# A hybrid decoder block on eight cores: merges spread over whole intervals with two importance buffers, and the last merge mixed with 17 gate/up pairs

## What was changed

- Lane B of chunks 0 and 1 mixes compressed and window steps, and chunk 0 takes four banks instead of three.
- The merge of chunk G stretches to the second transposition slot of chunk G+1, where the next merge starts; atoms of two matmuls weigh 2 and transposes weigh 6 in the spacing. An output atom waits for its own pair of mixed rows, not for all.
- There are two importance buffers, so a chunk's importance is started while the one before may still be ranked.
- The down-projection weights are cast from float32 to bfloat16 into a DRAM scratch from chunk 3 on, in 11 pieces, and loaded from there by SyncE's queue from slot tail+14 on.
- From slot tail+6 to tail+39 each slot has one half of a gate/up pair: pairs 0 to 16 of the first group, in banks 0 to 3, with their Silu and multiply.

```diff
@@ -1073,7 +1073,13 @@
                     left[(C, br, st["j"], g)] = left.get((C, br, st["j"], g), 0) + 1
-    B = Lane([st for C in range(NG) for st in parts[C][0] + parts[C][1]], lambda C, i: 5 + i % 3 if C < 2 else 5)
+    by_j = []
+    for C, gap in ((0, 3), (1, 2)):
+        cmp_, win = parts[C][0], parts[C][1]
+        for j in range(4):
+            by_j += [cmp_[j]] + (win[gap * j:gap * j + gap] if j < 3 else win[3 * gap:])
+    B = Lane(by_j + [st for C in range(2, NG) for st in parts[C][0] + parts[C][1]],
+             lambda C, i: 4 + i % 4 if C == 0 else 5 + i % 3 if C == 1 else 5)
     A = Lane([st for C in range(NG) for st in parts[C][2]], lambda C, i: 4 + i % 2 if C == NG - 1 else 4)
@@ -1236,7 +1242,7 @@
         if G + 1 < NG:
-            a, b = info[G]["yb1"] - 1, info[G + 1]["end"] + 4
+            a, b = info[G]["yb1"] - 1, info[G + 1]["yb1"] + 1
             if G == 0:
@@ -1254,10 +1260,11 @@
         low = a
+        size = [6 if at[0] == "t" else 2 for at in atoms]
         for x, at in enumerate(atoms):
...
                 low = info[G]["yb1"] + 2
-            n = max(a + x * w // len(atoms), low)
+            n = max(a + sum(size[:x]) * w // sum(size), low)
             if at[0] == "o":
@@ -1282,7 +1289,7 @@
     ca = Carver(c.angs[:].bitcast(BF16), 4096)
-    imp = ca.t(F32, 4, 2, 64)
+    imp = [ca.t(F32, 4, 2, 64)]
     selb = ca.t(BF16, 4, 2, 64)
@@ -1306,6 +1313,7 @@
     ss = [cv.t(F32, 4) for _ in range(4)]
+    imp.append(cv.t(F32, 4, 2, 64))
     wo_ld = sem("mwo_ld")
@@ -1351,8 +1359,11 @@
     wo_at = [info[1]["selw"] + 4 + 4 * i for i in range(4)]
-    wd_at = [info["tail"] + 2 + 4 * i for i in range(6)]
-    c.mhTc_v, c.mh_st, c.mhT_st = hTc_v, h_st, hT_st
+    wd_at = [info[3]["first"] + 25 * i for i in range(11)]
+    c.mhTc_v, c.mh_st, c.mhT_st, c.my_pe = hTc_v, h_st, hT_st, y_pe
+    gu_at = {info["tail"] + 6 + x: divmod(x, 2) for x in range(2 * c.NJ)}
+    gu_done = {n: J for n, (J, i) in gu_at.items() if i == 1}
+    wdl_at = {info["tail"] + 14 + 2 * q: q for q in range(11)}
 
@@ -1381,17 +1392,13 @@
             if n in wd_at:
-                if n == wd_at[0]:
-                    h.wait_ge(pv_pe, len(chains))
-                h.wait_ge(gt_pe, 16 * (NG - 1) + 2 * wd_at.index(n))
-                c.load_wd(h, wd_at.index(n))
+                c.cast_wd(h, wd_at.index(n))
             for C in range(NG):
                 if n == info[C]["first"]:
-                    if C:
-                        wait_pos(h, top_v, 32 * C)
+                    wait_pos(h, top_v, 32 * (C - 1))
                     h.wait_ge(btab_ld[C % 2], 16 * (C // 2 + 1))
                     for g in range(2):
-                        h.tensor_copy(out=imp[:, :, g, :], in_=btab[C % 2]).then_inc(imp0_p, 1)
+                        h.tensor_copy(out=imp[C % 2][:, :, g, :], in_=btab[C % 2]).then_inc(imp0_p, 1)
                 if n == info[C]["win"] and 1 <= C and C + 1 < NG:
@@ -1408,7 +1415,7 @@
                     wait_pos(h, imp_p, ch["ncmp"])
-                    h.tensor_tensor(out=imp[:, :, g, 1:64], in0=imp[:, :, g, 1:64], in1=tmi[ch["ncmp"] % 2][:, :, 1:64], op=ALU.add).then_inc(imp_p, 1)
+                    h.tensor_tensor(out=imp[C % 2][:, :, g, 1:64], in0=imp[C % 2][:, :, g, 1:64], in1=tmi[ch["ncmp"] % 2][:, :, 1:64], op=ALU.add).then_inc(imp_p, 1)
                 else:
@@ -1459,7 +1466,11 @@
         for n in range(ns_all):
-            if n == info["tail"] + 6:
+            if n - 1 in gu_done:
+                c.next_wr(h, gu_done[n - 1] + 4)
+            if n in wdl_at:
+                c.load_wd(h, wdl_at[n])
+            if n == info["tail"] - 6:
                 h.wait_ge(pv_pe, len(chains))
@@ -1612,12 +1623,14 @@
                                 h.wait_ge(tan_a, 16 * (G + 1))
-                                h.wait_ge(mix_v, 8 * (G + 1))
-                            h.wait_ge(mul_v, 16 * (G + 1))
+                            else:
+                                h.wait_ge(mul_v, 16 * (G + 1))
                         else:
...
                                 h.wait_ge(hTc_v, 4 * G + 1)
+                    if x == 0 and y == 0:
+                        h.wait_ge(mix_v, 8 * G + 2 * q + 2)
                     for dc in (2 * q, 2 * q + 1):
@@ -1632,6 +1645,11 @@
                     ins.then_inc(tr_pe, 1)
+            if n in gu_at:
+                J, i = gu_at[n]
+                if (J, i) == (0, 0):
+                    h.wait_ge(ex_a, max(s["e"] for s in steps if s["kind"] == "exp") + 1)
+                c.gate_up(h, J, i)
 
@@ -1644,6 +1662,8 @@
                     h.copy(out=hT[x % 2], in_=bkb(6 + x % 2)[:, 0:1024].rearrange("p (a b) -> p a b", a=8))._wait_ge(tr_pe, t + 1).then_inc(hTc_v, 1)
+            if n - 1 in gu_done:
+                c.silu(h, gu_done[n - 1])
             if n >= ns or steps[n]["kind"] != "exp":
@@ -1723,7 +1743,7 @@
                 qs, g = divmod(i, 2)
-                iv = imp[:, qs, g, :]
+                iv = imp[C % 2][:, qs, g, :]
                 v0 = 32 * C + 4 * i
@@ -1762,6 +1782,8 @@
                     xsn(4 * G + 3)
+            if n - 2 in gu_done:
+                c.act(h, gu_done[n - 2])
 
@@ -1775,8 +1797,8 @@
     actT = cv.t(BF16, 22, 512)
+    sgl = [cv.t(F32, 512) for _ in range(2)]
     hr = [cv.t(F32, D) for _ in range(3)]
-    sgl = [cv.t(F32, 512) for _ in range(2)]
     junk = cv.t(BF16, D)
@@ -1796,8 +1818,15 @@
 
+    wdc_ld = sem("fwdc_ld")
+
+    def cast_wd(h, q):
+        h.dma_start(out=c.wd_s[q], in_=c.wd_d[:, 2 * q:2 * q + 2, :]).then_inc(wdc_ld, 16)
+
     def load_wd(h, q):
-        h.dma_start(out=Wd[:, 2 * q:2 * q + 2, :], in_=c.wd_d[:, 2 * q:2 * q + 2, :]).then_inc(wd_ld, 16)
+        if q == 0:
+            h.wait_ge(wdc_ld, 11 * 16)
+        h.dma_start(out=Wd[:, 2 * q:2 * q + 2, :], in_=c.wd_s[q]).then_inc(wd_ld, 16)
 
@@ -1809,12 +1838,36 @@
 
-    c.load_wd, c.ffn_first_loads = load_wd, first_loads
+    def gu_bank(J, i):
+        return bk((4 if J >= 22 else 0) + 2 * (J % 2) + i)
+
+    def gate_up(h, J, i):
+        if i == 0:
+            if J % 22 == 0:
+                h.wait_ge(hT_ld[J // 22 % 2], 16 * (J // 44 + 1))
+            h.wait_ge(wr_ld[J % 4], 16 * (J // 4 + 1))
+            wait_pos(h, act_v, J - 1)
+        for k in range(8):
+            ins = h.matmul(gu_bank(J, i), wr[J % 4][:, i, k, :], hT[J // 22 % 2][:, :, k, :], start=k == 0, stop=k == 7, skip_group_check=True)
+        if i == 1:
+            ins.then_inc(gu_pe, 1)
+
+    def silu(h, J):
+        wait_pos(h, act_v, J - 1)
+        h.activation(out=sgl[J % 2], in_=gu_bank(J, 0), func=AF.Silu)._wait_ge(gu_pe, J + 1).then_inc(silu_a, 1)
+
+    def act(h, J):
+        h.tensor_tensor(out=actT[:, J % 22, :], in0=sgl[J % 2], in1=gu_bank(J, 1), op=ALU.mult)._wait_ge(silu_a, J + 1).then_inc(act_v, 1)
+
+    def next_wr(h, J):
+        h.wait_ge(gu_pe, J - 3)
+        load_wr(h, J)
+
+    c.cast_wd, c.load_wd, c.ffn_first_loads = cast_wd, load_wd, first_loads
+    c.gate_up, c.silu, c.act, c.next_wr = gate_up, silu, act, next_wr
+    NJ = c.NJ
 
     def gpsimd(h):
-        for q in range(6, 11):
-            h.wait_ge(gu_pe, 1 + 3 * (q - 6))
-            load_wd(h, q)
         for t in range(NT):
@@ -1830,9 +1883,10 @@
                 J = 22 * G + j
-                if J >= 4:
-                    h.wait_ge(gu_pe, J - 3)
-                    load_wr(h, J)
+                if J >= NJ + 4:
+                    next_wr(h, J)
+                if J == 18:
+                    h.wait_ge(c.my_pe, 16 * NG)
                 if j == 4 and G + 1 < NG:
@@ -1846,17 +1900,14 @@
         for G in range(NG):
-            h.wait_ge(hT_ld[G % 2], 16 * (G // 2 + 1))
             for j in range(22):
                 J = 22 * G + j
-                h.wait_ge(wr_ld[J % 4], 16 * (J // 4 + 1))
-                if J == 1:
+                if J < NJ:
+                    continue
+                if J == 23:
                     h.wait_ge(c.mhTc_v, 4 * NG)
-                wait_pos(h, act_v, J - 1)
-                for i in range(2):
-                    for k in range(8):
-                        ins = h.matmul(bk(4 + 2 * (j % 2) + i), wr[J % 4][:, i, k, :], hT[G % 2][:, :, k, :], start=k == 0, stop=k == 7, skip_group_check=True)
-                ins.then_inc(gu_pe, 1)
+                gate_up(h, J, 0)
+                gate_up(h, J, 1)
             if G == 0:
@@ -1864,7 +1915,7 @@
                     if qs == 0:
-                        h.wait_ge(act_v, 22 * G + part[-1] + 1)
+                        h.wait_ge(act_v, max(22 * G + part[-1] + 1, 21))
                     for n2 in range(2):
@@ -1872,9 +1923,8 @@
     def scalar(h):
-        for J in range(22 * NG):
-            wait_pos(h, act_v, J - 1)
-            h.activation(out=sgl[J % 2], in_=bk(4 + 2 * (J % 2)), func=AF.Silu)._wait_ge(gu_pe, J + 1).then_inc(silu_a, 1)
+        for J in range(NJ, 22 * NG):
+            silu(h, J)
 
@@ -1889,7 +1939,8 @@
                     wait_pos(h, dn_pe, 4 * G)
```

(5 more changed lines are left out.)

## The computation

```python
def hybrid_mixer(u, ...):
    ...
    y_a = differential_attention(dq, dk, dv, lam)
    y_a = rms_norm(y_a, diff_subln_g) * (1.0 - lam_init)
    y_a = y_a.reshape(B, S, A_WIDTH) @ w_branch_a
    ...
    o_c, o_s, o_w = nsa_attention(nq, k_cmp, v_cmp, k_sel, kv(vs_), k_win, kv(vw_))
    g = jax.nn.sigmoid(ngate.astype(jnp.float32)).reshape(B, S, 3, NSA_HEADS, 1).astype(u.dtype)
    y_b = g[:, :, 0] * o_c + g[:, :, 1] * o_s + g[:, :, 2] * o_w
    y_b = y_b.reshape(B, S, B_WIDTH) @ w_branch_b
    mg = jax.nn.sigmoid(mgate.astype(jnp.float32)).reshape(B, S, 2, D_MODEL).astype(u.dtype)
    return (mg[:, :, 0] * y_a + mg[:, :, 1] * y_b) @ w_out

def swiglu(u, w_gate, w_up, w_down):
    return (jax.nn.silu(u @ w_gate) * (u @ w_up)) @ w_down

def reference(x, ...):
    ...
        u = rms_norm(h, attn_norm_g[layer])
        h = h + hybrid_mixer(u, ...)
        u = rms_norm(h, ffn_norm_g[layer])
        h = h + swiglu(u, w_gate[layer], w_up[layer], w_down[layer])
    return rms_norm(h, final_norm_g)
```

## Baseline

| | us |
|---|---|
| time before, median of 3 runs | 3026.79 (3023.05 to 3382.1) |
| the profiled execution | 3025.76 |
| its span on the slowest core | 3024.2 |
| spans of the eight cores | 3011.9 to 3024.2 |
| busy: TensorE (PE), ScalarE (ACT), VectorE (DVE), GpSimd (POOL) | 2769.5, 1647.3, 1355.7, 630.2 |
| granted TensorE clock, mean of the core | 0.978 |

### Its profile

One profiled execution on the slowest core, in us unless ns is written; L12 is line 12 of the kernel. 1 busy time (PEld: TensorE's weight loads), 2 busy tenths in 40 slices (PEclk: granted clock), 3 DMA queues, 4 the chain that ended last, 5 costly groups with the idle time before them and its releaser, 6 DMA issues.

```text
span 3024.2 us, 62732 instructions; the slowest of 8 cores (3011.9 to 3024.2 us)
## 1 busy us (share of the span) xinstructions
PE 2769.5 (92%) x23267; PEld 1547.2 (51%) x23526; DVE 1355.7 (45%) x3547; ACT 1647.3 (54%) x2130; POOL 630.2 (21%) x986
## 2 busy tenths in 40 slices
PE   6998899989996889899999999978999999999997
PEld 3556666666554445555555555533444444444443
DVE  6664444545976676555553443223222222222222
ACT  4649999997664656678787889941110110110110
POOL 5651111112223443332322222011000000000000
PEclk9999999999998899999999999989999999999998
DMA  7426334132213342323232222255543343443441
GB/s 178 141 76 84 73 72 69 23 66 55 79 62 93 73 143 83 136 103 103 102 94 85 88 81 85 92 171 164 160 175 131 140 169 132 145 166 134 147 146 64
DMA packets 93750, 331.15 MB, mean 110 GB/s; under 512 B 16305, under 2 KB 26802, under 8 KB 87986
## 3 DMA queue, kind: packets, MB, share of 16 engines
q1 hardware_dynamic: 80098, 271.19, 26.0%
q0 software_dynamic: 13360, 55.94, 9.6%
HBM read 307.53 MB, written 76.55 MB: 127 GB/s over the span
## 4 chain that ended last, share of the span: by engine, by line
PE 72%; ACT 10%; DVE 8%; issue 8%; DMA 2%; POOL 0%; DVEq 0%; ACTq 0%; POOLq 0%; SPq 0%
PE pair L1858 20%; PE pair L1870 10%; ACT arena L579 7%; PE pair L1595 6%; PE pair L1555 6%; PE pair L1577 5%; PE pair L458 5%; PE pair L844 5%; PE pair L1605 3%; PE pair L1622 3%; PE pair L520 2%; ACT arena L1658 2%; PE pair L488 2%; PE pair L1550 2%; DMA arena<-wm_s 1%
## 5 line engine op out<-in xcount | busy, mean ns | idle before, releaser
L1658 ACT ACTIVATE arena<-pair 128x1024 bf16<-128x1024 f32 (+2 forms) x744 | 735.5, 1008 | 236.2 <-PE pair L1555 109.9
L1858 PE MATMUL pair<-arena 128*128 128x512 bf16 x2816 | 610.0, 379 | 0.0
L1877 ACT ACTIVATE arena<-pair 128x512 f32<-128x512 f32 x176 | 105.1, 597 | 767.8 <-PE pair L1858 767.8
L579 ACT ACTIVATE arena<-pair 128x1024 bf16<-128x1024 f32 (+1 forms) x544 | 489.4, 1110 | 16.7 <-PE pair L488 16.5
L1858 PEld LDWEIGHTS pair<-arena 128*128 128x128 bf16 x2816 | 275.8, 98 | 332.7 <-issue 1.1
L1577 PEld LDWEIGHTS pair<-arena 128*128 128x128 bf16 x5808 | 280.0, 99 | 188.6 <-issue 71.4
L1577 PE MATMUL pair<-arena 128*128 128x65 bf16 (+1 forms) x5808 | 313.4, 198 | 43.9 <-DVE arena L1691 25.1
L1555 PE MATMUL pair<-arena 128*128 128x512 bf16 (+3 forms) x1103 | 311.8, 366 | 21.9 <-ACT arena L1658 16.8
L1892 DVE TENSOR_TENSOR arena<-arena,pair 128x512 bf16<-128x512 f32 x176 | 121.0, 687 | 465.4 <-ACT arena L1877 465.4
L1870 PE MATMUL pair<-arena 128*128 128x512 bf16 x1376 | 302.2, 379 | 1.7
L520 PE MATMUL pair<-arena 128*128 128x129 bf16 x4224 | 292.9, 221 | 10.3 <-DVE arena L670 5.0
(11 more groups left out here) (179 smaller groups left out, 3059.5 us busy)
## 6 DMA issues: line engine op xcount, KB each, us to landing
arena<-wgu_s SPq DMA_DIRECT2D x176, 512.0 KB, 4.2
arena<-wm_s SPq DMA_DIRECT2D x64, 768.0 KB, 4.3
arena<-x SPq DMA_DIRECT2D x64, 512.0 KB, 5.1
arena<-xTn_s SPq DMA_DIRECT2D x16, 1024.0 KB, 5.5
h_s<-arena SPq DMA_DIRECT2D x32, 512.0 KB, 2.8
arena<-h_s SPq DMA_DIRECT2D x32, 512.0 KB, 5.1
y<-arena POOLq DMA_DIRECT2D x32, 512.0 KB, 3.3
wgu_s<-w_gu POOLq DMA_DIRECT2D x22, 512.0 KB, 6.5
```

The source lines that it names most:

```text
L579: h.activation(out=pbuf[n % NP].rearrange("p (s q) -> p s q", s=2)[:, :, 0:w], in_=src.rearrange("p (s q) -> p s q", s=2)[:, :, 0:w], func ...
L1658: h.activation(out=dst, in_=src, func=AF.Exp, scale=0.125)._wait_ge(qk_pe, s["e"] + 1).then_inc(ex_a, 1)
L1858: ins = h.matmul(bk(4 + 2 * (j % 2) + i), wr[J % 4][:, i, k, :], hT[G % 2][:, :, k, :], start=k == 0, stop=k == 7, skip_group_check=True)
```

## Forecast, written ahead of the run

TensorE was taken as the engine the end waits for in the last merge, but starved. Gains of 23 us there and 21 us in the attention, less 6 us for Silu/Tanh, gave 38 us off 3027: 2989 us, range 2966 to 3012.

## Measured

Change in run time: -0.95%.

| | before | after |
|---|---|---|
| undisturbed runs, us | 3023.05, 3025.73, 3026.79 | 2996.05, 2996.91, 2998.22 |
| ratio, 95% interval | | 0.9905 (0.9891 to 0.9920) |
| last yb transposition, us after the first exponential (cores 4 to 7) | 1068.1 | 1053.4 |
| from there to the Silu of pair 21 (cores 4 to 7) | 171.7 | 157.6 |
| from there to the end | 855.7 | 855.7 |

The kernel is 0.95% faster, some 29 us.

The account below looks back on a forecast made before the run.

Parts of the forecast that it names:

- the verdict (within 2%): Whole kernel: time within 2% of the 3027 us before, chance 0.84; faster by over 2% 0.12, slower 0.04.
- 23 - 6 = 17 us: Last merge: 23 us gained by filled idle time and a held-up clock, less 6 us for Silu alternating with Tanh.
- 17 gate/up pairs between the last merge's matmuls: Last merge: pairs fill TensorE's 19 us idle and hold the clock up, about 4.5 us more; taken as 23 us.
- the last merge's weights come late because of the casting loads of the down weights: Last merge: casting loads share the DMA engines with the merge weights; no size of its own.
- Tanh and Silu in turn would delay TensorE by 6 us: Last merge, ScalarE: some 16 alternations each delay TensorE a third to half a microsecond, 5 to 8 us, taken as 6.
- The strongest way to the other side: Rival: about 32 exposed table loads (41 us), spread merges delaying softmax as much as they fill; 3045 us, no chance given.
- spread merges of chunks 0 to 6 would fill the waits for readouts and top-k (21 us): Attention: merge matmuls fill waits of 25.1 us for readouts and 6.5 us for top-k; two thirds of 32 us.
- the second importance buffer lets work start without the top-k: Attention: the next chunk's compressed steps start without the top-k; part of the 21 us, no size of its own.

## Afterwards

### Why the prediction was right or wrong

The forecast was 2989 us (2966 to 3012); measured were 2996 to 2998 us. The direction held and so did the verdict (within 2%), and the gain was 29 us where 38 us were forecast. The reasons behind it were largely wrong, and that the sum came out near is in part luck: in the last merge 23 - 6 = 17 us were forecast, with the gate/up pairs filling the idle time and table functions taking some back, and neither had an effect that can be measured, while the moved casting loads, which had no term of their own, brought the measured 14.1 us; in the attention 21 us were forecast from waits that in fact rose, and 14.7 us came.

In what follows the attention ends with the last copy of the transposed attention output (yb), and the tail goes from there to the 22nd Silu of the feed-forward part, both as medians of cores 4 to 7.

- **That 17 gate/up pairs between the last merge's matmuls would fill TensorE's idle time (main part of 23 us): wrong.** With the pairs taken out and all else kept the kernel took 2998.2 us, the same as with them, and the tail 157.8 us against 157.6 us. The pairs filled the merge's own small waits (6.1 us), but TensorE then waited 4.7 us for the pairs' weights and 8.8 us for the merge's (7.5 us without pairs). With seven eighths of the bytes left out of the first group's gate/up weights and of the down weights, the kernel took 2983.0 us with the pairs and 2988.7 us without: the idle time was there for want of bytes, and the pairs need bytes early.
- **That the last merge's weights come late because of the casting loads of the down weights: right, and all of the tail's gain.** With the pairs out, putting the casting loads back took the tail from 157.8 to 171.7 us, the length before (on the median of all eight cores from 158.5 to 168.8 us), and the kernel from 2998.2 to 3005.5 us. The wait for merge weights, 19.9 us before, was counted as idle time that pairs would fill, where moving one kind of load removed more than half of it. Whether it was that the new loads cost the DMA engines less or that they start 25 us after the merge weights and not 8 us ahead of them, no run separates. The attention was 3.3 us longer with the early casts than without, a likely cost that the sum didn't have.
- **That Tanh and Silu in turn would delay TensorE by 6 us: wrong.** Between 1968 and 2122 us, 16 Tanh and 21 Silu ran with one table load of 1.3 us, and no wait of TensorE in the tail ends with either. The strongest way to the other side (41 us of table loads) fell with it. The Trainium skill, page "ScalarE: Activation LUTs", section "Table sets: the hidden batching unit", says that a load is due at a change of set, not of function, and has tanh in more than one set. The trace agrees: Tanh ran beside Exp without a load all through the attention, and beside Silu after the one load.
- **That spread merges of chunks 0 to 6 would fill the waits for readouts and top-k (21 us): wrong mechanism, size 14.7 us.** Those waits rose: TensorE's products with the values waited 49.4 us for readouts and masks on core 4 where it was 41.5 us, and the top-k wait went from 6.5 to 8.7 us. What fell was a term that the sum didn't have, the waits inside the merges, from 23.0 to 5.8 us: the steps of a merge stand wider apart, a transpose gets three times the room of two matmuls, and an output step waits for its own pair of mixed rows only, so results are ready when TensorE comes to them. With the merges of chunks 0 to 6 alone put back, these waits were 23.0 us again and the kernel took 3010.6 us, 13.7 us more than 2996.9 us.
- **That the second importance buffer lets work start without the top-k: right, for GpSimd.** Added to the kernel with the changed tail alone, it took away one wait of 6.7 us for a mask and brought the first yb transposition forward by 4.3 us, of which 2.4 us lasted. The new order of the compressed and window steps in chunks 0 and 1 brought 1.8 us in the first chunk, of which 0.2 us lasted; with it undone the kernel took 3001.9 us, which the intervals don't separate from the changed one.

The main cause of the measured outcome, then, is that the merges of chunks 0 to 6 were spread (their end, their spacing and their waits): undone, that costs 11.7 us of the attention (1065.1 against 1053.4 us) and 13.7 us of the kernel's 29 us. Beside it stands that the casting loads were moved out of the last merge: undone, with the pairs out, that costs 13.9 us of the tail and 7.3 us of the kernel, and the changed tail alone, with the attention of before, brought some 14 us (3013.2 us). The importance buffer and the order of steps make up a few microseconds, and the pairs bring none that can be measured.

Open are four things. The net of the spread merges in TensorE's idle time is 9.4 us (93.2 us undone, 83.8 us with them), as the waits for readouts and masks rose by 9.8 us; what makes up the rest of the 11.7 us isn't shown. Their gain stands by the fourth yb transposition and doesn't grow after it (the trace shows more waits for readouts and masks in the next stretch, 7.7 us for 3.9 us, but no run isolated this). Which of the three edits of the merges brings how much was not measured. And no run tells the cheaper loads from the later ones.

### What to carry to other kernels

Before filling idle time with other work, ask what the wait is for: if it ends with a DMA while the DMA engines are full, work that brings its own loads moves the wait. Look instead for loads that can go elsewhere: here a weight cast early into DRAM, and loaded in the narrow type behind the loads that TensorE waits for, took the wait from 19.9 to 7.5 us; then look for what the early cast costs where it went. A pipeline in small steps waits at each hand-over, so read an engine's waits by the instruction that waits, and give slow steps more room. And add up the waits that rose with those that fell, as filling one place can empty another.

### What the runs showed of the hardware

- Silu and Tanh ran with no table load between them: 21 and 16 of them, mixed, with one load of 1283 ns.
- Casting loads, on their own queue, held the DMA engines 2.4 times as long for each MB landed as the plain ones (6.7% against 2.8% of a 100 us window, kernel before) and 2.0 times as long in the kernel with the casting loads put back (19.1% for 3.15 MB against 41.5% for 13.75 MB).
- The granted clock fell with the waits. With the pairs out and the casting loads put back, core 4:

```profile
1985.00:1995.00 10.00, 0.18 (x1) 0.00 (x0) 1.38 (x2) 0.00 (x0) 0.39 (x1) 0.73 1.02 238
1995.00:2005.00 10.00, 2.22 (x5) 0.87 (x7) 0.00 (x0) 0.00 (x0) 0.00 (x0) 0.50 0.87 259
2005.00:2015.00 10.00, 10.00 (x43) 4.07 (x41) 2.75 (x4) 2.38 (x4) 0.61 (x2) 0.92 0.43 95
```

TensorE stood still in the first window (0.18 us busy), the clock was at its lower level (1.2 of 2.4 GHz) throughout the second, and at 0.92 on average in the third. There TensorE was busy all the time but ran 43 matmuls, where it runs 48 in a full window at 1.00 (2075 to 2085 us), so a long wait costs some of the work behind it too.
